# Two gather streams on one queue: the second issued twelve tiles behind the first instead of four

**Profiler page.** The page is one execution under the profiler, slowest core; times in us unless marked ns, Lnnn a source line. Parts: engine busy times, 40 slices in busy tenths (PEclk is TensorE's granted clock), DMA queues, the critical chain, the costliest instruction groups (busy, mean ns, idle before and its releaser), DMA issues. The chain is left out here.

```text
span 1969.4 us, 15072 instructions
## 1 busy us (share of the span) xinstructions
PE 1556.5 (79%) x4756; PEld 837.4 (43%) x4756; DVE 1112.6 (56%) x2496; ACT 353.3 (18%) x859; POOL 1000.5 (51%) x1088
## 2 busy tenths in 40 slices
PE   2999786889787767778797797967877777787776
PEld 2646672323333323333387776823333333333332
DVE  4524375646575765754356753567465757657442
ACT  0112111111112111121142331111111111111211
POOL 1101045755777777777400000367577766777773
PEclk9998797899888999888898978988988888898898
DMA  6964579998999999999655703799899999999996
GB/s 252 402 244 128 195 284 406 399 362 333 396 397 403 408 408 409 400 409 400 244 207 193 256 1 131 264 402 406 318 401 404 398 386 390 404 409 395 394 398 238
DMA packets 193650, 653.66 MB, mean 332 GB/s; under 512 B 20354, under 2 KB 21028, under 8 KB 190500
## 3 DMA queue, kind: packets, MB, share of 16 engines
q0 software_dynamic: 152064, 562.10, 73.0%
q1 hardware_dynamic: 40976, 89.47, 12.7%
q10 hardware_dynamic: 532, 1.13, 0.1%
HBM read 651.58 MB, written 1.05 MB: 331 GB/s over the span
## 5 line engine op out<-in xcount | busy, mean ns | idle before, releaser
L1403 PE MATMUL pair<-peer_v,peer_diag 128*128 128x512 f32 x2048 | 1016.9, 659 | 298.4 <-ACT peer_diag L1459 298.4
L1577 DVE SCALAR_TENSOR_TENSOR peer_u<-peer_u,pair 128x1024 f32<-128x1024 f32 x512 | 624.5, 1220 | 543.0 <-DMA peer_u<-in_peer_u,peer_idx 542.8
L1403 PEld LDWEIGHTS pair<-peer_v,peer_diag 128*128 128x128 f32 x2048 | 428.9, 213 | 879.7 <-issue 879.7
L1326 POOL DMA_INDIRECT peer_v<-in_peer_v,peer_idx x512 | 480.4, 938 | 267.5 <-PE pair L1403 148.7
L1326 POOL DMA_INDIRECT peer_u<-in_peer_u,peer_idx x512 | 484.0, 945 | 245.8 <-issue 119.8
L1459 ACT ACTIVATE peer_diag<-ident,peer_w 128x128 f32<-128x128 f32 x512 | 157.1, 388 | 445.4 <-DVE peer_w L1557 441.5
L1452 ACT ACTIVATE peer_act<-peer_dot 128x8 f32<-128x8 f32 x64 | 13.3, 208 | 611.9 <-DVE peer_u L1577 611.9
L404 PE MATMUL pair<-peer_xnT,peer_wst 128*128 128x256 f32 x512 | 114.6, 383 | 2.5 <-DVE peer_xnT L311 2.5
L404 PEld LDWEIGHTS pair<-peer_xnT,peer_wst 128*128 128x128 f32 x512 | 97.3, 192 | 16.2 <-DVE peer_xnT L311 3.3
L408 PE MATMUL pair<-ml_wst,ml_xnT 128*128 128x512 f32 x192 | 82.8, 593 | 0.9 <-ACT ml_xnT L746 0.9
L472 PE MATMUL pair<-fx_w_hi,fx_xhl 128*128 128x256 f32 x384 | 74.6, 295 | 0.0
(11 more groups left out here) (255 smaller groups left out, 1158.7 us busy)
## 6 DMA issues: line engine op xcount, KB each, us to landing
ml_ada_w<-in_ada_w POOLq DMA_DIRECT2D x16, 1024.0 KB, 8.2
peer_wst<-in_peer_wq SPq DMA_DIRECT2D x8, 2048.0 KB, 10.8
ml_wst<-in_a_w_in SPq DMA_DIRECT2D x6, 2048.0 KB, 20.4
fx_ada_w<-in_ada_w SPq DMA_DIRECT2D x24, 512.0 KB, 4.8
ada_ada_w<-in_ada_w SPq DMA_DIRECT2D x8, 1024.0 KB, 7.2
ml_ada_w<-in_ada_w POOLq DMA_DIRECT2D x16, 512.0 KB, 3.9
peer_wst<-in_kv_ada_w SPq DMA_DIRECT2D x4, 2048.0 KB, 16.7
peer_u<-in_peer_u,peer_idx POOLq DMA_INDIRECT x512, 6.3
```

Source lines behind the costliest of these rows:

```text
L1326: eng.indirect_dma_start(slot[:, :], None, rows, bass.IndirectOffsetOnAxis(ap=idx[:, i, k:k + 1], axis=0)).then_inc(landed, 16)
L1403: mm = eng.matmul(acc[g][:, cols], diag[n % DIAGS][:, :], vb[n % V_SLOTS][:, cols], start=(k == 0), stop=(k == SEL - 1))
L1577: eng.scalar_tensor_tensor(out=u, in0=u, scalar=1.0, in1=x_tok[g][:, :], op0=ALU.mult, op1=ALU.mult, accum_out=dot[:, n:n + 1]).then_inc(d ...
```

**Old kernel.**

| what | before |
|---|---|
| median of 3 runs (lowest to highest) | 1975.67 us (1970.91 to 1992.64) |
| the profiled execution, its own time | 1971.26 us |
| its span | 1969.4 us |
| granted TensorE clock, mean | 0.888 |
| TensorE matmul busy | 1556.5 us (79%) |
| VectorE busy | 1112.6 us (56%) |
| GpSimd busy | 1000.5 us (51%) |
| ScalarE busy | 353.3 us (18%) |
| indirect gathers (queue q0) | 562.10 MB, 73.0% of the DMA engines' span |
| HBM read and written | 331 GB/s over the span |

**Task.**

```python
PEER_HEADS = 8; PEER_KEYS = 128; PEER_TOPK = 16      # 128 experts for each token
def chunk(xc):                                        # 128 tokens at a time
    q = (xc @ wq).reshape(T, PEER_HEADS, 2, PEER_HALF)
    s = jnp.einsum('thpd,pkd->thpk', q, subkeys)
    s_top, i_top = lax.top_k(s, K)
    cand_s = (s_top[:, :, 0, :, None] + s_top[:, :, 1, None, :]).reshape(T, PEER_HEADS, K * K)
    cand_i = (i_top[:, :, 0, :, None] * PEER_KEYS + i_top[:, :, 1, None, :]).reshape(T, PEER_HEADS, K * K)
    best_s, pos = lax.top_k(cand_s, K)
    idx = jnp.take_along_axis(cand_i, pos, axis=-1)
    gate = jax.nn.softmax(best_s, axis=-1)
    u_sel = jnp.take(u, idx, axis=0)
    act = jax.nn.gelu(jnp.einsum('thkd,td->thk', u_sel, xc), approximate=False)
    v_sel = jnp.take(v, idx, axis=0)
    return jnp.einsum('thk,thkd->td', gate * act, v_sel)
```

**Change tried.** The constant LAG goes from 4 to 12. It has one use, in the loop in which GpSimd issues the gathers: v tile m is now issued after u tile m + 12, and the last twelve v gathers follow the last u gather. The slots, their waits and all other engines' code stay.

```diff
     U_SLOTS = 8
     V_SLOTS = 10
-    LAG = 4
+    LAG = 12
     BATCH = 8
     DIAGS = 8
```

**Effect.** The edit saved 2.7% of the run time.

| what | before | after |
|---|---|---|
| median of 10 runs (lowest to highest) | 1979.12 us (1970.91 to 1992.64) | 1926.42 us (1923.33 to 1929.96) |
| the profiled execution, its own time | 1971.26 us | 1925.28 us |
| its span | 1969.4 us | 1923.5 us |
| granted TensorE clock, mean | 0.888 | 0.964 |
| HBM read and written | 331 GB/s | 339 GB/s |

The ratio is 0.9727, with a 95% interval of 0.9702 to 0.9751: 2.7% faster. The two profiled executions lie 46 us apart, the medians 53 us; the runs of before spread over 22 us, those of after over 7 us.

A forecast was written before the change was run, and what follows sets the result against it. DMA was taken to bound the steady state at 2.56 us per pair of gathers. Gains of 27 us at side products, 8 us at smaller dips and 3 us at stretch ends summed to 38 us: 1938 us, range 1914 to 1970.

The forecast's parts named there:

- DMA bounds the steady state: In the two gather stretches, a u and v pair takes 2.56 us at 410 GB/s; TensorE follows at 1.99 us a tile.
- most of GpSimd's 148.7 us of waits for TensorE go: Ahead of v gathers, most of 139 waits on TensorE's sums should go; about 42 us of them are plain issue.
- only those count where DMA runs short: In the gathers, many of GpSimd's remaining waits cost nothing because DMA still has a queue.
- 27 us at the side products: Where side products hold TensorE 7.03 us, rates of 319, 370 and 318 GB/s lose 27 us against 410.
- 8 us for the smaller dips elsewhere: Smaller dips in the transfer rate away from the side products were put at another 8 us.
- 3 us at the ends of the two stretches of gathers, less a slower start: Each stretch's end gains some 3 us, its last u tile issued eight v gathers earlier, less a start with u tiles alone.
- a clock that stays low because TensorE works in small pieces: In the gathers, two-product pieces with gaps cost over 2.56 us a tile, ending near 2000 us; slower by over 1%: 0.10.

**Why the prediction was right, and which term was too small.**

**The main cause.** With the lag at four and ten v slots, a v gather waited for the sum of the tile fourteen places behind the u tile just issued. The first sum of a batch can begin only when the dot product ten places on is done, since weights are made for eight tiles at a time and two tiles into the next batch; and a u tile takes some three places of 2.56 us from its issue to its dot product (6.3 us to land, 1.2 us of VectorE). Ten and three of the fourteen places leave one of slack, and the sum itself outlasts it when TensorE starts slowly. In the timeline before, a batch starts after 3.25 us of idling, and GpSimd then waits 1.21 us for a sum:

```profile
593.81 15.67 PE L1403 MATMUL pair<-peer_v,peer_diag 128*128 128x512 f32 x32 [3.25 <-ACT peer_diag L1459]
...
597.39 0.94 POOL L1326 DMA_INDIRECT peer_v<-in_peer_v,peer_idx  x1 [1.21 <-PE pair L1403]
```

In the ten microseconds from 600 us on, the rate was 377 and then 383 GB/s. GpSimd issues in order, so each late sum also held back the u gathers behind it. The transfers, which bound the kernel, ran out of queued work. With a lag of twelve the sum is 22 places behind, and they never run short: in 24 windows of 50 us they had lost 45.7 us against 409 GB/s and lose none now, and from the first u gather to the last sum the two layers are 48.6 us shorter. That it is this distance, two runs show that reached 16 places by two ways: a lag of four with twelve v slots took 1949.67 us at a clock of 0.891, a lag of six with ten slots 1944.24 us at 0.883, where the kernel before has 0.888. What these two still lost, some 15 us, lies at the side products (vector products that TensorE does between the sums); the clock was 1.00 in their first 50 us before the change already. That a distance of 22 places removes this rest too was run with the lag alone, not with more slots.

**That DMA bounds the steady state, at 2.56 us for the u and v gather of a tile: right.** In the timeline after the change, TensorE is paced by exactly that:

```profile
900.17 1.98 PE L1403 MATMUL pair<-peer_v,peer_diag 128*128 128x512 f32 x4 [0.58 <-DMA peer_v<-in_peer_v,peer_idx]
902.73 1.98 PE L1403 MATMUL pair<-peer_v,peer_diag 128*128 128x512 f32 x4 [0.58 <-DMA peer_v<-in_peer_v,peer_idx]
905.29 1.98 PE L1403 MATMUL pair<-peer_v,peer_diag 128*128 128x512 f32 x4 [0.58 <-DMA peer_v<-in_peer_v,peer_idx]
```

The starts are 2.56 us apart. The Trainium skill, in "DMA: Bandwidth & Descriptors", section "Where 436 GB/s comes from", gives 435 GB/s as the ceiling of the ports into SBUF, and about 358 GB/s, half of a stack's 716 GB/s for each of two cores, as the limit on the HBM side that binds such loads. The 409 GB/s here, held for 600 us with one core at work, lie above that share and below that ceiling; the measurement decides.

**That most of GpSimd's 148.7 us of waits for TensorE go, and that only those count where DMA runs short: right.** 139 x 0.30 = 42 us of them were plain issue, which leaves 107 us. 46.0 us remain, in 71 waits; 74.0 us now go to u slots, and neither costs anything. Whoever had taken the 107 us of real waiting as the gain would have doubled it.

**27 us at the side products, for each of which TensorE stops the sums for 7.03 us: right as a sum over the windows, too large as their share.** The three windows of 50 us around them lost 26.9 us before, and with the lag at twelve they lose none. With the side products cut to an eighth, the same windows at the old lag still lose 4.8 us, which belong to batch borders, and the kernel took 1960.35 us instead of 1979.87. So 20 to 22 us are theirs.

**8 us for the smaller dips elsewhere: this term was too small.** It was put down by eye. The other windows of 50 us, added up, give 18.8 us, and with the side products cut short the change of lag is still worth 32.7 us. The dips come at the borders between batches. This is the trace before, in windows of 5 us around one border (stretch and length; busy us and instructions of TensorE, its weight loads, VectorE, ScalarE and GpSimd; granted TensorE clock, DMA share, GB/s):

```profile
312.00:317.00 5.00, 3.54 (x9) 1.28 (x7) 3.55 (x7) 0.21 (x1) 3.90 (x4) 1.00 1.02 409
317.00:322.00 5.00, 0.00 (x0) 0.00 (x0) 3.54 (x8) 0.00 (x0) 3.74 (x4) 0.58 1.03 409
322.00:327.00 5.00, 4.43 (x6) 1.88 (x7) 2.74 (x6) 2.45 (x8) 1.35 (x2) 0.50 1.02 409
327.00:332.00 5.00, 5.00 (x12) 2.31 (x11) 2.35 (x5) 0.00 (x0) 3.63 (x5) 0.90 1.02 404
332.00:337.00 5.00, 5.00 (x13) 2.15 (x12) 2.39 (x5) 1.72 (x3) 3.78 (x5) 1.00 1.01 398
```

TensorE is out of weights and idle, its clock falls to 0.50 (1.2 of 2.4 GHz), the first sums of the new batch are slow, GpSimd issues two gathers in 5 us instead of four, and 5 to 10 us later the rate sags. In windows of 50 us most such losses are 1 to 4% and easily missed one by one; the deepest, 374 GB/s from 1600 us on, followed two waits of 1.6 us close together, with eight transposes on TensorE between the sums.

**3 us at the ends of the two stretches of gathers, less a slower start: not there.** Transfers and last sums of the first layer, before and then after:

```profile
955.00:960.00 5.00, 5.00 (x13) 2.28 (x12) 1.40 (x3) 1.45 (x6) 2.46 (x3) 1.00 1.02 406
960.00:965.00 5.00, 5.00 (x13) 2.13 (x12) 0.00 (x0) 1.31 (x5) 0.00 (x0) 1.00 0.39 139
965.00:970.00 5.00, 5.00 (x13) 2.23 (x12) 0.00 (x0) 0.00 (x0) 0.00 (x0) 1.00 0.00 0
970.00:975.00 5.00, 4.99 (x12) 1.90 (x10) 0.00 (x0) 0.00 (x0) 0.00 (x0) 1.00 0.00 0
```

```profile
940.00:945.00 5.00, 5.00 (x13) 2.27 (x12) 0.00 (x0) 0.80 (x2) 0.07 (x1) 1.00 0.62 224
945.00:950.00 5.00, 5.00 (x13) 2.23 (x12) 0.00 (x0) 0.00 (x0) 0.00 (x0) 1.00 0.04 16
950.00:955.00 5.00, 5.00 (x13) 2.14 (x12) 0.00 (x0) 0.00 (x0) 0.00 (x0) 1.00 0.00 0
955.00:960.00 5.00, 1.03 (x3) 0.19 (x1) 2.76 (x4) 0.00 (x0) 0.00 (x0) 1.00 0.00 0
```

139 GB/s over 5 us is 1.7 us at 409, so transfers end near 962 us and sums at 975 us; after, near 943 and 956 us. Either way 13 us of sums follow. In both layers, before and after, the last sum starts 16.3 us after the last v gather is issued. The u tiles end earlier, but the last twelve v tiles land faster than TensorE sums them. Nor was the start slower: the first sum came 32.3 us after the first u gather, in place of 37.1 and 34.6 us.

**The rival, a clock that stays low because TensorE works in small pieces: it went the other way.** The pieces of 1.98 us with gaps of 0.58 us run at a granted clock of 1.00; it was the idle 5 us between batches that brought the half clock, and the mean rose from 0.888 to 0.964. The Trainium skill, in "TensorE: Matmul & The Clock Gate", section "HAM oscillation — how this bites in real kernels", tells of groups of products with waits for data between them that start at the low clock each time; the trace before agrees, though its waits are for the diagonals: 0.50 at the start of the batch above; after, without the long waits, most windows of the gathers show 1.00. Of the gain, the higher clock can account for the smaller part only. Extra products that kept TensorE busy between batches at the old lag took the kernel from 1979.87 to 1974.53 us, and from 1980.94 to 1974.42 us when left out at the side products, and they themselves lengthened the ends of the two layers by 8.6 us together. So the low clock cost some 10 to 15 us at the old lag, by making the dips at the borders deep. Two more v slots took off 30 us with the clock at 0.891: with two places more, a slow start no longer reaches the transfers.

The terms 27 + 8 + 3 gave 38 us and 1938 us; 27 + 19 + 0 is what the windows show, 46 us, and the median moved by 53 us. The 3 us that were not there made up for a little of the 11 us missing in the second term; that much was luck. The 7 us between 46 and 53 are not settled: the profiled execution of before, at 1971.26 us, is one of its faster ones.

**What to carry to other kernels.**

Where two gather streams share one in-order queue, write down how far back the slowest wait reaches (lag plus slots) and compare it with when that result can be there, batches and side work included; what is missing shows as dips in the transfer rate, whoever waits. Add up the dips over the whole stretch, small ones too, against the rate of an undisturbed window: that sum, not the waits of the issuing engine, came within 3 us of what the gathers gained here. Two more slots and a lag longer by two did the same for it, and a longer lag needs no memory. And count what a probe costs by itself: the extra products hid more than half of what the higher clock gave back.

**What the runs showed of the hardware.**

A longer time from issue to landing (16.3 us instead of 6.3 us) went with a higher rate (407 to 410 GB/s throughout, instead of dips to 318); it measures the queue, not slowness. TensorE in pieces of 1.98 us with gaps of 0.58 us kept a granted clock of 1.00, while the same work in runs of 16 us with some 5 us between had 0.80 to 0.93 in windows of 50 us.
